# Filler products in TensorE's waits, and a routing list made one step later, in an eight-layer fp32 network

### What is the reference?

```python
scores = jax.nn.sigmoid(jnp.dot(xt, router_w))
sel = scores + router_b
group_score = lax.top_k(sel.reshape(-1, N_GROUPS, GROUP_SIZE), TOP_K)[0].sum(-1)
top_group = jnp.argmax(group_score, axis=-1)
in_group = expert_group[None, :] == top_group[:, None]
_, idx = lax.top_k(jnp.where(in_group, sel, -jnp.inf), TOP_K)
gate = jnp.take_along_axis(scores, idx, axis=-1)
gate = gate / gate.sum(-1, keepdims=True)
...
for e in range(N_EXPERTS):
    h = jax.nn.silu(xt @ w_gate[e]) * (xt @ w_up[e])
    out = out + combine[:, e:e + 1] * (h @ w_down[e])
```

### What does the change do?

It adds calls of `pe_idle_work` ahead of many of TensorE's waits and raises the counts of those that were there; where a call stands ahead of a wait for a later buffer, a wait for the bank's earlier readers is put in front of it. In the packed layers `dve_list_overflow` moves from behind the router into the step of the first expert, behind the last two blocks of its up weights, and ScalarE's wait for the list ("routed") moves with it.

```diff
@@ -567,6 +567,7 @@
         pe_turn(pe, ph, last)
+        pe_idle_work(pe, 3, 2)
         pe_down(pe, ph, last)
@@ -1095,6 +1096,10 @@
         pe.wait_ge(s.gut_out, 2 * (x0 + e) + 2)
+        if e == 1:
+            pe.wait_ge(s.pickT_out, 2 * (ph.experts // 2 * ph.r + 2))
+        if e in (1, ph.experts - 1):
+            pe_idle_work(pe, 1, 2)
         if e:
@@ -1288,7 +1294,6 @@
             act_pair_x(act, ph, 0, half)
-        act.wait_ge(sem("routed"), ph.r + 1)
         act_pair_pickT(act, ph, 0, 3)
@@ -1319,6 +1324,8 @@
                 act_gate_or_up_out(act, ph, e, 1)
+            if e == 0:
+                act.wait_ge(sem("routed"), ph.r + 1)
             if ahead:
@@ -1377,7 +1384,6 @@
         dve_router(dve, ph)
-        dve_list_overflow(dve, ph)
         for half in range(2):
@@ -1396,6 +1402,8 @@
                     dve_block(dve, ph, e, 1, kg)
+            if e == 0:
+                dve_list_overflow(dve, ph)
             if e:
@@ -1444,6 +1452,7 @@
         E = ph.experts
+        pe_idle_work(pe, 7, 2)
         pe.wait_ge(s.xT_ready, ph.n_xT)
@@ -1451,7 +1460,7 @@
         mm.then_inc(sem("logits"), 1)
-        pe_idle_work(pe, 7, 1)
+        pe_idle_work(pe, 7, 6 if isinstance(ph, Packed) else 3)
         pe.wait_ge(sem("chosen"), ph.r + 1)
@@ -1459,6 +1468,7 @@
         pe.matmul(PS[:, ph.lg_bank + 1, 2 * E:3 * E], ones, M[:, 1, :], start=False, stop=True).then_inc(sem("counted"), 1)
+        pe_idle_work(pe, 7, 1)
@@ -1861,10 +1871,12 @@
-        if not isinstance(ph, Mixer):
-            pe_idle_work(pe, 0, 5)
+        if isinstance(ph, Packed):
+            pe_idle_work(pe, 0, 8)
+        elif not isinstance(ph, Mixer):
+            pe_idle_work(pe, 0, 7)
         else:
-            pe_idle_work(pe, 0 if ph.kind == "even" else piece_bank(ph, len(ph.pieces)), 3)
+            pe_idle_work(pe, 0 if ph.kind == "even" else piece_bank(ph, len(ph.pieces)), 5)
@@ -1982,7 +1994,7 @@
-    def pe_piece(pe, ph, k, xt, turned, all_read=False):
+    def pe_piece(pe, ph, k, xt, turned, all_read=False, idle=0):
@@ -1995,6 +2007,7 @@
         b = piece_bank(ph, k)
+        pe_idle_work(pe, b, idle)
         if k in ph.split:
@@ -2228,6 +2241,7 @@
         def pe(pe_):
+            pe_idle_work(pe_, 4, 2)
             for n in range(2):
@@ -2321,7 +2335,7 @@
                 pe_first_piece(pe_, ph, (x_hi, x_lo), turned=True)
-                pe_piece(pe_, ph, 1, (x_hi, x_lo), turned=True)
+                pe_piece(pe_, ph, 1, (x_hi, x_lo), turned=True, idle=3)
                 all_taken(pe_, ph, 1)
@@ -2342,6 +2356,8 @@
+                all_taken(pe_, ph, 2)
+                pe_idle_work(pe_, 2, 2)
                 all_taken(pe_, ph, out_at)
@@ -2593,6 +2610,8 @@
             pe_.wait_ge(sem("probT"), b0 + h + 1)
+            if h == 3:
+                pe_idle_work(pe_, 6, 2)
             wait(pe_, sem("att_out"), b0 + h)
@@ -2683,7 +2702,7 @@
             pe_piece(pe_, ph, 3, x, turned=True)
-            pe_piece(pe_, ph, 4, x, turned=False)
+            pe_piece(pe_, ph, 4, x, turned=False, idle=4)
             all_taken(pe_, ph, 4)
@@ -2697,6 +2716,8 @@
             pe_att(pe_, 0)
+            pe_.wait_ge(sem("probT"), b0 + 2)
+            pe_idle_work(pe_, 6, 2)
             pe_gla_scores(pe_, 0)
@@ -2999,6 +3020,7 @@
             pe_first_piece(pe_, ph, (x_hi, x_lo), turned=False, all_read=True)
+            pe_idle_work(pe_, 2, 4)
             all_taken(pe_, ph, 1)
```

### Where does the old version spend its time?

How to read it: one execution, slowest core, us unless ns; L and a number is a source line. 1 busy time by engine, 2 the same in 40 slices (tenths; PEclk the granted TensorE clock), 3 DMA queues, 4 the chain that set the end, 5 groups by cost and what they waited for, 6 DMA issues and landing times. The chain is left out here.

```text
span 2354.3 us, 29279 instructions
## 1 busy us (share of the span) xinstructions
PE 2210.3 (94%) x11084; PEld 1804.7 (77%) x11084; DVE 1819.5 (77%) x2179; ACT 1489.7 (63%) x1879; POOL 34.7 (1%) x53
## 2 busy tenths in 40 slices
PE   8889999899899997998999798999999999999996
PEld 6767888696678886866887567888888888888885
DVE  2578999655889997756553667888898888989897
ACT  3438888532488885533443454777787777877774
POOL 0000000000000000000000000000000000000000
PEclk9979999899799999999999898999999999999999
DMA  8269999544599986515661208998998989989892
GB/s 289 76 243 354 357 354 349 186 131 151 213 364 349 352 319 187 157 37 197 220 216 67 58 1 329 333 393 324 336 380 322 394 324 346 370 328 388 323 360 90
DMA packets 315296, 621.87 MB, mean 264 GB/s; under 512 B 13436, under 2 KB 108380, under 8 KB 315152
## 3 DMA queue, kind: packets, MB, share of 16 engines
q1 hardware_dynamic: 310848, 608.43, 72.3%
q0 software_dynamic: 3872, 11.28, 1.6%
q10 hardware_dynamic: 432, 0.23, 0.1%
HBM read 618.84 MB, written 1.06 MB: 263 GB/s over the span
## 5 line engine op out<-in xcount | busy, mean ns | idle before, releaser
L952 DVE TENSOR_TENSOR block_lo<-gu_raw,block_hi 128x1024 fp32r<-128x1024 f32 x396 | 468.7, 1221 | 56.6 <-ACT block_hi L864 49.7
L864 ACT CAST block_hi<-gu_raw 128x1024 fp32r<-128x1024 f32 x396 | 410.1, 1051 | 73.0 <-PE ps L759 39.1
L759 PE MATMUL ps<-block_hi,xe_hi 128*128 128x512 f32 x792 | 314.2, 397 | 0.6 <-DVE xe_lo L977 0.6
L759 PE MATMUL ps<-block_hi,xe_lo 128*128 128x512 f32 x792 | 309.7, 391 | 0.0
L759 PE MATMUL ps<-block_lo,xe_hi 128*128 128x512 f32 x792 | 309.2, 390 | 0.0
L1341 DVE TENSOR_TENSOR block_lo<-gu_raw,block_hi 128x1024 fp32r<-128x1024 f32 x256 | 298.6, 1219 | 9.2 <-ACT block_hi L1229 7.5
L952 DVE TENSOR_TENSOR block_lo<-dn_raw,block_hi 128x1024 fp32r<-128x1024 f32 x198 | 235.3, 1223 | 38.9 <-ACT block_hi L864 35.2
L1229 ACT CAST block_hi<-gu_raw 128x1024 fp32r<-128x1024 f32 x256 | 252.3, 1049 | 10.6 <-PE ps L1090 9.5
L864 ACT CAST block_hi<-dn_raw 128x1024 fp32r<-128x1024 f32 x198 | 203.8, 1049 | 39.3 <-PE ps L759 36.5
L1090 PE MATMUL ps<-block_hi,pair_x 128*128 128x512 f32 x512 | 205.5, 401 | 0.0
L1090 PE MATMUL ps<-block_lo,pair_x 128*128 128x512 f32 x512 | 202.2, 395 | 0.0
(11 more groups left out here) (447 smaller groups left out, 3956.3 us busy)
## 6 DMA issues: line engine op xcount, KB each, us to landing
gu_raw<-moe_w_gate SPq DMA_DIRECT2D x99, 1024.0 KB, 8.4
gu_raw<-moe_w_up SPq DMA_DIRECT2D x99, 1024.0 KB, 8.4
dn_raw<-moe_w_down SPq DMA_DIRECT2D x99, 1024.0 KB, 9.2
gu_raw<-w_gate SPq DMA_DIRECT2D x64, 1024.0 KB, 7.5
gu_raw<-w_up SPq DMA_DIRECT2D x64, 1024.0 KB, 7.5
dn_raw<-w_down SPq DMA_DIRECT2D x64, 1024.0 KB, 7.5
gu_raw<-even_w_in SPq DMA_DIRECT2D x12, 1024.0 KB, 11.0
gu_raw<-ffn_w_gate SPq DMA_DIRECT2D x11, 1024.0 KB, 5.5
```

What stands on the lines that cost most here:

```text
L759: mm = pe.matmul(PS[:, part, :], (B.xehi, B.xelo)[pa][e % 2][:, k, :], (B.whi, B.wlo)[pw][:, b, (k % 2) * 512:(k % 2 + 1) * 512], start=(k ...
L864: nc.scalar.copy(B.whi[:, wide_buffer(ph, block), :], src).then_inc(s.dn_hi if block[2] == 2 else s.gu_hi, 1)
L952: nc.vector.tensor_tensor(B.wlo[:, b, :], wide_raw(ph, *block)[0], B.whi[:, b, :].bitcast(F32), SUB).then_inc(s.dn_lo if block[2] == 2 els ...
```

### How long did it take before?

| | before |
|---|---|
| median of runs | 2359.99 us |
| the profiled execution, its span | 2356.7 us, 2354.3 us |
| TensorE (PE) busy | 2210.3 us, 94% |
| VectorE (DVE) busy | 1819.5 us, 77% |
| ScalarE (ACT) busy | 1489.7 us, 63% |
| mean granted TensorE clock | 0.963 |
| PE's wait for the normalised x, ahead of the turns (L1895) | 17.5 us in 7 waits, longest 3.8 |
| PE's wait for y_lo in the packed layers (L1105) | 18.4 us in 16 waits, longest 2.7 |
| PE's wait for the choice of experts (L1457) | 8.4 us in 3 waits, longest 3.6 |
| PE's wait for cat_lo before the mixers' last products (L2016) | 6.6 us in 3 waits, longest 2.6 |

### What was expected?

TensorE, busy 94% of the span, was taken as paced by transfers in the 64-token expert layers and VectorE chains between layers. Savings of 10 + 4 + 13 = 27 us gave 2333 us, range 2312 to 2351.

### Did it help?

Faster: a run takes 0.87% less time than it did.

The changed kernel takes 2337.72 us (median of four runs, 2336.45 to 2338.66) against 2359.43 us before (four runs, 2355.85 to 2360.7): ratio 0.9913, 95% interval 0.9899 to 0.9926. In a second session it took 2338.76 us against 2360.4 us (ratio 0.9906, 0.9889 to 0.9923). That is 21.7 us less, 0.9%.

A forecast was written before the change was run, and what follows sets the result against it.

The forecast's parts named there:

- The list moved into the first expert's step: Both 64-token layers: overflow list holds VectorE about 6 us before pair_x and later weight blocks; moving it saves 5 us each, 10.
- The clock in routing: Packed layers' routing: at kept clock four gather groups take 1.06 instead of 1.91 us each; with router products 2 us per layer, 4.
- The clock elsewhere: Mixer ends, layer norms, second and last expert dips, last layer's start: kept clock could give about 25 us; half taken, 13.
- The 20 us at half clock where the last layer starts: Start of the last layer, said to be bound by TensorE: counted within the about 25 us for keeping the clock elsewhere.
- The way to the other side: Packed routers: clock falls anyway, five added products at 2.05 us delay counting about 5 us per layer; near 2370 us; slower 0.05.

### Why the prediction held in its range, and where its steps were wrong

The forecast was 2333 us, 2312 to 2351; measured were 2337.7 us. The main cause of the gain is the kept clock of TensorE: the time at half clock fell from 174 to 75 us, and with the fillers alone, the list where it was, the kernel took 2337.89 us against 2362.66 us, all of the gain. That the forecast came near is in part luck: it had 10 us for the list, where the runs show none, and 17 us for the clock, where the fillers alone brought 24.8 us.

- **The list moved into the first expert's step: 10 us expected, none measured. This is the step that failed.** The prediction held that the list keeps back the weight blocks and the transfers behind them by 5 us in each of the two 64-token layers, and that behind the first blocks it lies under transfers. With the list alone moved the kernel took 2362.78 us against 2362.66 us. VectorE paces the first experts: the list takes its 6 us wherever it stands. Ahead of pair_x (the gathered tokens' low part) it fell partly into time in which VectorE would have waited for the gather, which ran at half clock: with it moved away, VectorE waited 0.95 + 2.65 us there and no longer the 3.47 us later. With the clock kept, TensorE waited 6.19 us for pair_x with the list in place; with it moved 0.38 us there, and 4.23 us behind the list. The move then brings some 2 us at the start of each of the two layers, and no gain in the time of the kernel.
- **The clock in routing, 4 us expected for both packed layers: about right.** With the fillers alone VectorE made the seventh expert's first up block 2.7 and 2.1 us earlier behind the layer norm. The mechanism held for the gather (1.06 for 1.91 us per group). The logits took 4.21 us for 4.52, so nothing was to be had there. The clock was not held through all of routing: in each of the two layers it was at half for about 7 us in the logits and the fillers behind them and for about 7 us more in the products behind the list, instead of for 27 us on end.
- **The clock elsewhere, half of 25 us: 13 expected.** By layers, in the two traces: the first mixer 3.8 us (5.8 less the 2 us of the start), latent attention 4.3, the dense layer 1.6, and the end of the first packed layer 2.4; against that 0.4 lost in the second mixer, 0.3 in the third, and 3.1 at the end of the second packed layer, where the clock now fell in one turn and scatter. That is 8.3 us, and with 4.5 + 4.7 us at the starts of the two packed layers, the 2 us of the execution's start and 0.3 in the last layer it is the 19.8 us by which the two spans differ. In the latent attention, the kernel before and the changed one:

```profile
1319.94 1.52 PE L3005 MATMUL ps<-con,mla_c 128*128 128x128 f32 x6 [4.02 <-DVE mla_c L3133]
1322.56 12.04 PE L3018 MATMUL ps<-gu_raw,mla_cT 128*128 128x512 f32 x24 [0.68 <-ACT mla_cT L3079]
```

```profile
1302.85 0.84 PE L3027 MATMUL ps<-con,mla_c 128*128 128x128 f32 x6 [0.59 <-DVE mla_c L3155]
1304.59 10.57 PE L3040 MATMUL ps<-gu_raw,mla_cT 128*128 128x512 f32 x24 [0.68 <-ACT mla_cT L3101]
```

  These shares are those of one pair of executions, and the traced one of the kernel before (2356.7 us) is faster than most of its others. They do not add up over many: with the new fillers outside the expert layers alone, and the list in place, ten executions had a median of 2356.91 us against 2360.4 us (ratio 0.9986, 0.9970 to 1.0002), where the two traces put 9 us into these layers (3.8 + 4.3 + 1.6 - 0.4 - 0.3). So the fillers in the expert layers are needed for most of the gain, and its split between the layers stays open.
- **The 20 us at half clock where the last layer starts, counted among the 25 us: 0.3 us came.** The layer took 930.3 for 930.6 us, since the clock was not kept: it came back in routing, TensorE then waited 1.3 us for xe_lo of VectorE with no filler, and it fell again under the first expert's products, 14 us at half clock in all where it had been 20. These windows of the kernel after show it:

```profile
1420.00:1425.00 5.00, 4.91 (x36) 3.85 (x35) 4.90 (x9) 1.57 (x3) 0.00 (x0) 1.00 1.06 392
1425.00:1430.00 5.00, 3.16 (x9) 2.72 (x10) 5.00 (x8) 0.76 (x3) 0.00 (x0) 0.59 1.02 403
1430.00:1435.00 5.00, 5.00 (x18) 3.92 (x18) 2.56 (x3) 2.09 (x2) 0.00 (x0) 0.73 1.05 386
```

  With the fillers alone that second fall did not come (7 us at half clock) and the layer took 928.0 us; a kept clock is worth some 2.6 us there.
- **The way to the other side, fillers late by 5 us per packed router: 2.2 and 1.7 us came true.** Six fillers took 8.31 and 7.57 us for 5.5. Taking two of them away removed the overrun and left the time where it was (2337.98 us); in the trace the second packed layer then began with 17 us at half clock on end.

A half-clock microsecond is not worth half a microsecond. 99 us less at half clock brought 20 us of span, 0.2 us each. The Trainium skill, page "TensorE: Matmul & The Clock Gate", section "Terms", puts the penalty at the throttled time times the missing share of the clock; worked out by it, an estimate, the gain would be 50 us. The measurement decides: part of the time at half clock lay under VectorE's chains, in which TensorE has nothing to do, as the choice of the experts at the routers (a wait of 3.6 us before) or the last layer norm: in the last 14.5 us of the changed kernel's execution the clock is at half for 11 us and TensorE runs nothing. The Trainium skill, same page, section "What's actually happening", says that the throttled state is the default and that activity releases it. The traces agree as far as they go: with the waits filled the time at half clock is 75 us for 174, and fillers do not release it at once: in the first packed layer it fell while TensorE computed the logits and stayed at half for about 7 us while TensorE went on with the six fillers, which took 8.31 us.

### What carries over to other kernels?

Products without use in TensorE's waits pay where TensorE's own products stand next on the path once the wait is over (here the gather; in single traces also the output products of a mixer and the first products of latent attention, though the median of ten executions did not show these); where another engine paces the stretch, little of the kept clock is left: with two fillers ahead of the second expert's turn VectorE waited 0.45 us for its next block, without them 1.16 us, a gain of 0.7 us. Moving serial work of the pacing engine to another place does not shorten it: look for that engine's idle time on both sides of the move first, and at what speed its partner runs in the gap. And a change of some microseconds moves the stretches at half clock that follow, so compare the starts of layers, and several executions, before a part is given its share.

### What did the runs show of the hardware?

The same instructions, with the same waits, were met by half clock in one execution and not in another, of two kernels that differ only in where the list stands: the turns behind waits of 1.93 and 2.67 us took 3.43 and 3.38 us in one execution and 1.97 us in another. The kernel before took 2354.68 to 2364.0 us in thirteen executions on one chip, four of them up to 2355.43 and nine from 2362.4 on, with mean granted clocks of 0.963 and 0.960 to 0.961; on another chip its thirteen, from 2355.95 to 2363.26 us, had no such gap. The change with its filled waits took 2336.1 to 2340.68 us in eight. With the fillers outside the expert layers alone it was 2348.73 to 2364.6 us in ten: a part of the waits filled did not narrow the spread.
